# Two arena homes for the merge's weights, and thirteen staging pieces instead of five

### What is the reference?

```python
x = x + 0.5 * swiglu(rmsnorm(x), w1, w3, w2)           # d_ff 2816
x = x + hybrid_mixer(rmsnorm(x), ...)
x = x + cross_attention(rmsnorm(x), rmsnorm(mem), ...)  # 4 heads, 256 memory tokens
x = x + 0.5 * swiglu(rmsnorm(x), ...)
return rmsnorm(x)

def hybrid_mixer(h, ...):
    q, k, v, r, a_code, u, ga, gb = split_cols(h @ w_in, IN_SIZES)
    log_a = log_sigmoid(a_code @ w_alpha + b_alpha) / 16
    o = gla_chunked(q, k, v, log_a)                 # gated linear attention, 4 heads
    y_a = (rmsnorm_per_head(o) * silu(r)) @ w_up_a
    z = per_group(trailing_mean(u) - u, pool_mix) * pool_scale
    y_b = z @ w_up_b
    return (sigmoid(ga) * y_a + sigmoid(gb) * y_b) @ w_mix_out
```

### What does the change do?

The staging pieces of the stored constants are thirteen instead of five; the eight new ones lie at 90 to 98 KB of the arena. Two new arena tiles of 8 KB per partition, at 73 and 81 KB, take the folded pooling map (`yb`) and the second half of gate B (`gb1`); their loads are issued behind step 9 of the recurrence's twelve. The second half's `ya1` now follows `ga1` at the start of the merge, and both halves of the output projection are loaded behind step 6 of the merge, in plain ring order.

```diff
+NMST = 13
-    mst = [ov(f"mst{i}", 50 + i, [128, 512], BF16) for i in range(5)]
+    mst = [ov(f"mst{i}", 50 + i if i < 5 else 85 + i, [128, 512], BF16) for i in range(NMST)]
+    xs = [ov(f"xs{i}", 73 + 8 * i, [128, SLOT_ELEMS], BF16) for i in range(2)]
+    def xload(i, src, reads=()):
+        st, b = xs[i]
+        S.dma("pool", [(st[:], src)], reads, b, f"dma:xs{i}")
+        return st, b[0]
     def to_dram(bk, bb, dram, db_, key, scale=1.0):
-        i = next(ms_rr) % 5
+        i = next(ms_rr) % NMST
             if i < 4:
                 pool(i, 1)
+            if i == 9:
+                pend["yb"] = xload(0, wpb_d, wpb_db)
+                pend["gb1"] = xload(1, win_d[10])
         S.label = "mix/merge"
-        pend["yb"] = wload(wpb_d, reads=wpb_db)
         pend["ga1"] = wload(win_d[8])
+        pend["ya1"] = wload(wupa_d[1])
         for i in range(16):
-            if i == 6:
-                pend["gb1"] = wload(win_d[10])
-                pend["ya1"] = wload(wupa_d[1])
             if i + 2 < 16:
                 G(i + 2)
             Y(i)
-            if i == 7:
-                wo0 = wload(wmix_d[0], slot=(base + 4) % NSLOT)
-            if i == 13:
-                wo1 = wload(wmix_d[1], slot=(base + 1) % NSLOT)
-        slot_rr[0] = base + 2
+            if i == 6:
+                wo0 = wload(wmix_d[0])
+                wo1 = wload(wmix_d[1])
```

### What did one profiled run look like?

How to read it: one execution, slowest core, us unless ns; L and a number is a source line. 1 busy time by engine, 2 the same in 40 slices (tenths; PEclk the granted TensorE clock), 3 DMA queues, 4 the chain that set the end, 5 groups by cost and what they waited for, 6 DMA issues and landing times.

```text
span 3277.2 us, 41968 instructions; the slowest of 8 cores (3264.9 to 3277.2 us)
## 1 busy us (share of the span) xinstructions
PE 3161.0 (96%) x15568; PEld 1471.3 (45%) x15568; DVE 1177.1 (36%) x1880; ACT 907.1 (28%) x1391; POOL 219.4 (7%) x335
## 2 busy tenths in 40 slices
PE   6979999999999999999999999999999999999997
PEld 2534454444444454444444445444444444444443
DVE  2222753521321363451221156353132227435212
ACT  3110541421211153241221135142122115414211
POOL 0000110000000020000000002000000001100000
PEclk9989999999999999999999999999999999999998
DMA  8675525334664533434383353254347353324343
GB/s 162 116 136 94 86 52 122 87 70 72 116 121 71 91 65 63 131 60 78 63 167 70 63 94 78 42 151 71 63 96 138 62 94 72 61 69 90 67 73 87
DMA packets 55879, 292.25 MB, mean 89 GB/s; under 512 B 5504, under 2 KB 11008, under 8 KB 31104
## 3 DMA queue, kind: packets, MB, share of 16 engines
q0 software_dynamic: 38448, 249.25, 41.8%
q1 hardware_dynamic: 17232, 40.30, 3.6%
HBM read 495.78 MB, written 22.02 MB: 158 GB/s over the span
## 4 chain that ended last, share of the span: by engine, by line
PE 91%; DVE 3%; DMA 3%; issue 1%; ACT 1%; DVEq 0%; SPq 0%; ACTq 0%; POOLq 0%
PE psum_all L104 90%; DVE sb_hT L378 1%; DMA sb_slot<-w_in 1%; DMA kq_s<-ov_mst 1%; DMA vo_s<-ov_mst 1%; PE psum_all L120 1%; DMA ov_xin<-x 0%; ACT ov_sq L356 0%; ACT L368 0%; DVE sb_xT L951 0%; ACT ov_rstd L370 0%; ACT ov_lnv L368 0%; DVE ov_nmx L986 0%; DVE ov_pwA L706 0%; DVE sb_xT L378 0%
## 5 line engine op out<-in xcount | busy, mean ns | idle before, releaser
L104 PE MATMUL psum_all<-sb_hT,sb_slot 128*128 128x512 bf16 x7936 | 1754.4, 381 | 41.7 <-DMA sb_slot<-w_in 17.7
L104 PEld LDWEIGHTS psum_all<-sb_hT,sb_slot 128*128 128x128 bf16 x7936 | 776.0, 98 | 978.5 <-issue 65.9
L104 PE MATMUL psum_all<-ov_gated,sb_slot 128*128 128x512 bf16 x2816 | 611.4, 379 | 0.0
L491 DVE TENSOR_TENSOR ov_gated<-psum_all,ov_sl 128x512 bf16<-128x512 f32 x352 | 243.3, 691 | 903.5 <-PE psum_all L104 846.8
L488 ACT ACTIVATE ov_sl<-psum_all 128x512 bf16<-128x512 f32 x352 | 209.8, 597 | 918.4 <-PE psum_all L104 861.9
L104 PEld LDWEIGHTS psum_all<-ov_gated,sb_slot 128*128 128x128 bf16 x2816 | 275.6, 98 | 332.2
L356 ACT ACTIVATE ov_sq<-sb_xT 128x2048 bf16<-128x2048 f32 x64 | 121.3, 1907 | 586.5 <-DVE sb_xT L512 178.0
L104 PE MATMUL psum_all<-sb_slot,sb_hT 128*128 128x512 bf16 x1024 | 237.0, 381 | 12.6 <-DVE sb_hT L378 4.9
L132 POOL DMA_DIRECT2D sb_slot<-ffn_w x176 | 93.1, 530 | 1951.4 <-PE psum_all L104 1920.0
L378 DVE SCALAR_TENSOR_TENSOR sb_hT<-sb_xT,sb_small,ov_rstd 128x512 bf16<-128x512 f32 x192 | 130.0, 746 | 69.5 <-ACT ov_rstd L370 69.5
L104 PEld LDWEIGHTS psum_all<-sb_slot,sb_hT 128*128 128x128 bf16 x1024 | 98.0, 98 | 122.4 <-issue 18.0
(11 more groups left out here) (120 smaller groups left out, 1834.0 us busy)
## 6 DMA issues: line engine op xcount, KB each, us to landing
sb_slot<-ffn_w POOLq DMA_DIRECT2D x88, 1024.0 KB, 9.6
sb_slot<-ffn_w POOLq DMA_DIRECT2D x88, 704.0 KB, 7.2
sb_slot<-w_in POOLq DMA_DIRECT2D x44, 1024.0 KB, 10.4
out<-sb_xT SPq DMA_DIRECT2D x16, 1024.0 KB, 10.8
ov_xin<-x SPq DMA_DIRECT2D x14, 1024.0 KB, 14.2
sb_slot<-w_up_a POOLq DMA_DIRECT2D x8, 1024.0 KB, 14.0
sb_slot<-w_mix_out POOLq DMA_DIRECT2D x8, 1024.0 KB, 8.8
sb_slot<-kq_s POOLq DMA_DIRECT2D x8, 1024.0 KB, 10.3
```

Source lines behind the costliest of these rows:

```text
L104: ("ins", (lambda e, o=o, l=l, r=r, st=st, sp=sp: e.matmul(o, l, r, start=st, stop=sp)), i == n - 1)
L491: S.op("dve", lambda e, b3=b3, slt=slt, j=j, s=s: e.tensor_tensor(out=gated[:, j, s * SUB:(s + 1) * SUB], in0=b3[:], in1=slt[:], op=ALU.mult),
```

### What were the times without the change?

| what | value |
|---|---|
| time, median of three runs | 3278.39 us |
| profiled execution, its own time | 3278.74 us |
| span of its slowest core (core 6) | 3277.2 us |
| spans of the eight cores | 3264.9 to 3277.2 us |
| TensorE matmul (PE) busy | 3161.0 us, 96% |
| VectorE (DVE) busy | 1177.1 us, 36% |
| ScalarE (ACT) busy | 907.1 us, 28% |
| chain that ended last | PE 91%, DVE 3%, DMA 3% |

### What was expected?

The prediction took TensorE, busy 96% of the span, to bound the kernel. Both terms lie on its chain, so they sum: 3,278 - 24 - 27 = 3,227 us, range 3,216 to 3,246.

### What happened to the run time?

The edit saved 1.5% of the run time.

| | before | after |
|---|---|---|
| time, median | 3278.47 us | 3227.7 us |
| profiled execution, its own time | 3278.74 us | 3227.05 us |
| span of the slowest core | 3277.2 us (core 6) | 3225.5 us (core 1) |
| spans of the eight cores | 3264.9 to 3277.2 us | 3219.7 to 3225.5 us |

The ratio is 0.9846 (95% interval 0.9824 to 0.9868): 50.8 us less, of which the interval leaves 43 to 58.

What follows compares the result with a forecast made beforehand.

Steps and rivals of the forecast that it cites:

- The merge, sized at 24 us: Second half of each tile's merge: four TensorE waits for gate B's late load, 17.7 us, plus 6 us of slow matmuls, go.
- slow matmuls: Behind the waits: eight matmuls run slow, about 1.5 us each time in four merges, about 6 us in the storing phase.
- the rival: Merge, from a follow-up: loads sharing DMA engines delay gate B; alone, waits under 1 us, 3,227 to 3,232 us; no chance given.
- the way to the other side: Recurrence and storing phase: earlier weight loads crowd the DMA engines, TensorE waits there, time stays about 3,280 us; no separate chance.
- The storing phase, sized at 27 us: First tile, constants folded and stored: thirteen staging pieces instead of five remove 27 of 29 us, waits and slow matmuls.
- The allowance of 2 us that was to stay: Storing phase: 27 of 29 us taken, since a late evacuation may remain, though eight PSUM banks cover some 9 us.

### Why was the prediction right?

**The merge, sized at 24 us.** The step: in each of four merges TensorE waits for the second half of gate B, because its load is issued when the first half has freed its slot; 17.7 us of waiting and 1.5 us of slow matmuls each time. The waits went from 17.7 to none, and in the first tile's merge the two groups took 3.45 us instead of 9.89. The slow matmuls were sized from the first merge and a little low: over the four they cost 1.3, 2.8, 1.7 and 1.7 us, 7.5 and not 6. With the two arena homes (places of their own, outside the ring, which keeps its five slots for the other weights and not four, as the prediction has it) and five pieces the kernel took 26 us less than before (19 to 33). What counts is when the load is issued: with the home kept and the load issued where it used to be, no other weight load of its core beside it, it still took 10.1 us to land in the first merge, TensorE came for it after 5.5, the waits were 14.4 to 18.2 us by core, and the kernel took 3253.6 us instead of 3227.7. That the load shared the DMA engines with the core's other loads was the rival, and it fell. That the earlier loads would crowd the DMA engines and make TensorE wait elsewhere was the way to the other side; with the whole change no single wait for weights is longer than 0.6 us on any core, and in the merges there is none.

**The storing phase, sized at 27 us.** The step: five staging pieces are fewer than a burst of eight stores and what has not yet landed, so the evacuations wait, and with them VectorE, ScalarE and TensorE; 23 us of waiting and 6 us of slow matmuls, of which 27 can go. The stretch from the first storing burst to the end of the pooling fold went from 89.9 to 62.5 us, 27.4 less. With the thirteen pieces alone that stretch was as short as with the whole change, while the merge's waits stayed; the time fell by 18 us (9 to 26), by 23 us in six of the eight executions, which is less than the stretch shows, and the profiled execution has some 4 us of new waits for weights elsewhere. With eight pieces the storing phase's waits were 4.4 to 7.8 us by core, against 1.7 with thirteen, and the kernel took 3232.45 us. So it is the number of pieces against the stores in flight. The allowance of 2 us that was to stay fits in size, but not in its reason: the prediction had a late evacuation in mind, and the 1.7 us that are left are a wait for VectorE, which scales the pooling map right behind a product of the feed-forward; no store is in that chain.

**The slow matmuls belong to the sum.** In the run with gate B's load late and alone, behind a wait of 4.80 us, eight matmuls were issued in 3.37 us (474.91 to 478.28), 0.42 us each, at a granted clock of 0.50; in steady flow it is 1.73 us for eight, 0.216 us each, at 1.00. These are the clock's two levels, 1.2 and 2.4 GHz. From before to after, the granted clock rose from 0.85 to 1.00 in the storing phase and from 0.96 to 1.00 in the first merge. The Trainium skill ("TensorE: Matmul & The Clock Gate", section "HAM oscillation — how this bites in real kernels") says that a wait for data between groups of matmuls sends the clock down, so that the next group starts slow; this trace agrees, with 3.57 us modelled for the eight matmuls behind the wait against 1.89 us without one. Not every wait does it: behind the 1.72 us that are left at the pooling fold the eight took 1.89 us. With the waits alone, 17.7 + 21.3 us, the sum would have come to 3,239 us.

**The two terms add.** 27.4 us and 17.7 + 7.5 = 25.2 us make 52.6; the spans differ by 51.7, the medians by 50.8. About one microsecond was given back, in longer waits at the normalizations (29.4 + 20.4 us against 29.3 + 19.6). Little could be: TensorE is busy for 96% of the span before and 98% after. That the forecast of 3,227 us lies within 1 us of the 3227.7 measured is in part luck, since the merge's slow matmuls were put 1.5 us too low and that about covers what was given back.

**The main cause** of the measured 50.8 us is therefore that TensorE no longer waits at two places for a DMA: 27 us in the first tile's storing phase, by more staging pieces, and 24 to 25 us in the four merges, by a load that is issued earlier. The two arena homes are more than that needs: with one home for the pooling map, and gate B in the ring slot which that sets free, the kernel took 3227.0 us.

### What carries over to other kernels?

Price a wait of TensorE by its length and by the slow matmuls behind it; here TensorE's busy time fell by 14.5 us for the same matmuls, more than a quarter of the 51.7 us by which the span shrank. A weight's place in a ring (the few buffers that weights pass through in turn) sets its time of issue: compare the time between issue and first use with the landing time of that very load, and move only the load that misses it. Staging for stores is sized by the stores still in flight when the next burst comes, not by one burst; the stores themselves need not become faster, as the median landing after the change (11.2 us against 3.7 for the product of the memory values and the output weights) shows. The Trainium skill ("DMA: Bandwidth & Descriptors", section "Rules for kernel authors") advises to issue a DMA early and to wait for it late; both parts of this change bear it out, with a median of 13.2 us of landing hidden for gate B's load and one of up to 15.9 us for the stores.

### What did the runs show of the hardware?

A megabyte in SBUF is not one price. Gate B's slab, stored as 32-bit floats and written as bf16, took 8.6 to 10.3 us in the four merges with no other weight load of its core beside it; the pooling map, which lies in DRAM as bf16 and fills as much of SBUF, took 5.3 us at the median before the change and 7.0 us after it, with other loads beside it. That the type in DRAM makes the difference was not varied by itself. And a store of 128 KB that landed in 1.9 us at the median (the pooling fold's, before, with the DMA engines at a share of 0.53) took 15.9 us when it was issued while weight loads were in flight (a share of 1.03, from 217 to 226 us).
